# Two heads' experts chosen ahead of the others, and their first rows requested during the last query job

**Profile.** One profiled execution on the slowest core, in us unless ns is written; L12 is line 12 of the kernel. 1 busy time (PEld: TensorE's weight loads), 2 busy tenths in 40 slices (PEclk: granted clock), 3 DMA queues, 4 the chain that ended last, 5 costly groups with the idle time before them and its releaser, 6 DMA issues.

```text
span 3072.2 us, 32067 instructions
## 1 busy us (share of the span) xinstructions
PE 2738.2 (89%) x12706; PEld 1960.4 (64%) x12706; DVE 1676.7 (55%) x2506; ACT 842.7 (27%) x1233; POOL 672.0 (22%) x647
## 2 busy tenths in 40 slices
PE   8999999999999999978998778787787897777789
PEld 8999899988999887877798233333333333333347
DVE  5444555544555554444566688755555555555555
ACT  4444544433444444314453000000000100000023
POOL 0000000000000000000001555565544555455410
PEclk9999999999999999978999888899999999999999
DMA  7555555555555556442253999999999999999984
GB/s 242 165 165 165 172 182 181 187 195 192 183 188 183 188 181 208 152 122 69 91 184 127 421 422 422 418 422 422 422 422 415 421 422 421 422 422 422 422 326 148
DMA packets 229983, 839.78 MB, mean 273 GB/s; under 512 B 16215, under 2 KB 23731, under 8 KB 163812
## 3 DMA queue, kind: packets, MB, share of 16 engines
q0 software_dynamic: 73728, 536.90, 42.1%
q1 hardware_dynamic: 155084, 298.44, 29.5%
q10 hardware_dynamic: 1048, 2.70, 0.2%
HBM read 835.86 MB, written 2.13 MB: 273 GB/s over the span
## 4 chain that ended last, share of the span: by engine, by line
PE 63%; DMA 21%; DVE 7%; POOL 4%; issue 3%; ACT 1%; ACTq 0%; POOLq 0%; DVEq 0%
DMA vrows<-in_peer_u,idxc 17%; PE bank L1973 9%; PE bank L1559 8%; PE bank L1561 8%; PE bank L1562 8%; PE bank L1581 7%; PE bank L1583 7%; PE bank L1585 7%; DMA big<-in_peer_u,idxc 4%; DVE vrows L1436 3%; POOL idxc L2090 1%; POOL vrows L2099 1%; PE bank L1905 1%; PE bank L1906 1%; PE bank L1907 1%
## 5 line engine op out<-in xcount | busy, mean ns | idle before, releaser
L893 DVE TENSOR_TENSOR wl<-raw,wh 128x1024 fp32r<-128x1024 f32 (+1 forms) x544 | 653.2, 1210 | 709.1 <-ACT wh L511 708.5
L511 ACT CAST wh<-raw 128x1024 fp32r<-128x1024 f32 (+1 forms) x544 | 560.7, 1037 | 745.2 <-PE bank L1562 374.3
L1581 PE MATMUL bank<-Ah,wh 128*128 128x256 f32 x1792 | 508.7, 284 | 0.0
L1583 PE MATMUL bank<-Al,wh 128*128 128x256 f32 x1792 | 507.3, 283 | 0.0
L1585 PE MATMUL bank<-Ah,wl 128*128 128x256 f32 x1792 | 507.2, 283 | 0.0
L1436 DVE CUSTOM_DVE_ANT_0 big<-big,tmp 128x2048 f32<-128x2048 f32 x128 | 288.3, 2290 | 252.1 <-DMA big<-in_peer_u,idxc 252.1
L1436 DVE CUSTOM_DVE_ANT_0 vrows<-vrows,tmp 128x2048 f32<-128x2048 f32 x128 | 288.2, 2289 | 232.7 <-DMA vrows<-in_peer_u,idxc 232.6
L791 ACT ACTIVATE hgel<-hcur,rstd 128x2 f32<-128x2 f32 x128 | 37.8, 295 | 1215.3 <-DVE hcur L1436 1215.3
L1581 PEld LDWEIGHTS bank<-Ah,wh 128*128 128x128 f32 x1792 | 344.2, 192 | 0.4 <-issue 0.2
L1583 PEld LDWEIGHTS bank<-Al,wh 128*128 128x128 f32 x1792 | 344.3, 192 | 0.1
L1585 PEld LDWEIGHTS bank<-Ah,wl 128*128 128x128 f32 x1792 | 344.2, 192 | 0.0
(11 more groups left out here) (301 smaller groups left out, 3804.3 us busy)
## 6 DMA issues: line engine op xcount, KB each, us to landing
raw<-in_mlp_w SPq DMA_DIRECT2D x128, 1024.0 KB, 5.2
raw<-in_sb_w_qkv SPq DMA_DIRECT2D x48, 1024.0 KB, 5.1
raw<-in_w_in SPq DMA_DIRECT2D x28, 1024.0 KB, 5.0
raw<-in_sb_w_o SPq DMA_DIRECT2D x16, 1024.0 KB, 5.1
raw<-in_w_out SPq DMA_DIRECT2D x16, 1024.0 KB, 5.2
raw<-in_peer_w_q SPq DMA_DIRECT2D x16, 1024.0 KB, 5.1
raw<-in_ple_w_gate SPq DMA_DIRECT2D x16, 1024.0 KB, 5.3
tmp<-line SPq DMA_DIRECT2D x4, 768.0 KB, 7.1
```

What stands on the lines that cost most here:

```text
L511: nc.scalar.copy(whv[hq % 4][:, :, 0:width], raw_half[hq][:, :, 0:width]).then_inc(hi_done, 1)
L893: V_.tensor_tensor(wlv[hq % 4][:, :, 0:width], raw_half[hq][:, :, 0:width], whf[hq % 4][:, :, 0:width], ALU.subtract).then_inc(split_done, 1)
L1581: nc.tensor.matmul(o, whv[s][:, c, bs_], xh[:, kc, :], start=kc == 0 and b % 2 == 0, stop=False, skip_group_check=True)
L1583: nc.tensor.matmul(o, whv[s][:, c, bs_], xl[:, kc, :], start=False, stop=False, skip_group_check=True)
```

**Timings so far.**

| what | before |
|---|---|
| median of 3 runs (lowest to highest) | 3073.9 us (3073.87 to 3074.68) |
| profiled execution, its span | 3074.07 us, 3072.2 us |
| granted TensorE clock over the span | 0.953 |
| indirect row transfers | 73728 packets, 536.90 MB, 42.1% of the span of 16 DMA engines |
| all other large transfers | 155084 packets, 298.44 MB, 29.5% |
| VectorE dots of rows, 128x2048 each | 2290 ns each |
| chain that ended last, by engine | PE 63%, DMA 21%, DVE 7%, POOL 4%, issue 3%, ACT 1% |

**Task.**

```python
qp = (xt @ w_q).reshape(T, PEER_HEADS, 2, PEER_QUERY_DIM // 2).astype(jnp.float32)
scores = jnp.einsum('thpd,hpkd->thpk', qp, sub_keys.astype(jnp.float32))
s_top, i_top = lax.top_k(scores, PEER_TOPK)
cand_s = (s_top[:, :, 0, :, None] + s_top[:, :, 1, None, :]).reshape(T, PEER_HEADS, n_cand)
cand_i = (i_top[:, :, 0, :, None] * PEER_N_KEYS + i_top[:, :, 1, None, :]).reshape(T, PEER_HEADS, n_cand)
best_s, best_pos = lax.top_k(cand_s, PEER_TOPK)
idx = jnp.take_along_axis(cand_i, best_pos, axis=-1)
g = jax.nn.softmax(best_s, axis=-1).astype(xn.dtype)
...
h = jax.nn.gelu(jnp.einsum('td,thkd->thk', xc, u_tab[ic]), approximate=False)
return jnp.einsum('thk,thkd->td', gc * h, v_tab[ic])
```

**Patch.** The experts of heads 0 and 1 alone are chosen first, in pieces between the splits of the third query job; heads 2 and 3 become a block of their own, chosen in the row loop from a copy of their scores (`scr_b`). GpSimd requests the four `u` tiles of groups 0 and 1 as soon as heads 0 and 1 have their expert numbers, and the four `v` tiles of these groups when the halves of the last job's raw weights that they overwrite have been split. Groups 2 and 3 are requested when TensorE has ended the last job. VectorE does the dots of groups 0 and 1 after all the splits of the last job. Some tiles lie elsewhere, so that the early ones don't meet live data. The helpers take a block (half, first head, heads) instead of a half and a pair index; what they compute for a head is unchanged, and that part of the diff is left out.

```diff
-        early = (v3(big, 8192, 4, P), v3(big, 8704, HH, 256), v3(big, 9728, HH, 256), v3(big, 10752, SH, TOPK))
+        early = (v3(big, 8192, 4, P), v3(big, 8704, 2, 256), v3(big, 9216, 2, 256), v3(big, 9728, 2 * TOPK, TOPK))
+        scr_b = v3(best, 3584, 4, P)
+        blocks = ((0, 0, 2), (0, 2, 2), (0, 4, 4), (1, 0, 4), (1, 4, 4))
         late = (v3(best, 0, 4, P), v3(best, 512, HH, 256), v3(best, 1536, HH, 256), v3(best, 2560, SH, TOPK))
...
-        ubuf = [rows_in(big, (0, 1)), rows_in(big, (2, 6)), rows_in(vrows, (4, 5)), rows_in(vrows, (6, 7))]
-        vbuf = [rows_in(vrows, (0, 1)), rows_in(vrows, (2, 3)), rows_in(big, (3, 4)), rows_in(big, (5, 7))]
+        ubuf = [rows_in(big, (6, 7)), rows_in(big, (5, 4)), rows_in(vrows, (4, 5)), rows_in(vrows, (6, 7))]
+        vbuf = [rows_in(vrows, (0, 1)), rows_in(vrows, (2, 3)), rows_in(big, (0, 1)), rows_in(big, (2, 3))]
...
+            def best_weights(block):
+
+                act.wait_ge(best_shift, block + 1)
+                m, h0, nh = blocks[block]
+                nc.scalar.activation(bv[:, 0:nh], bv[:, 0:nh], ACT.Exp, scale=rstd[:, m:m + 1]).then_inc(best_exp, 1)
...
+                if j == 3:
+                    best_weights(0)
...
+            nc.scalar.copy(scr_b, scm[0][1]).then_inc(scm_moved, 1)
             nc.scalar.copy(eacc[:, 3072:4096], big[:, 5120:6144]).then_inc(scm_moved, 1)
             for m in range(MT):
                 nc.scalar.copy(scr[1 + m][0], scm2[m]).then_inc(scm_moved, 1)
             take_scores(3, [scr[1 + m][1] for m in range(MT)])
...
-            best_weights(0)
             for i in range(per // 2):
                 for g in range(GROUPS):
                     gelus(0, i, g)
                     step = GROUPS * i + g
-                    if step in (10, 18, 26):
-                        best_weights((step - 2) // 8)
+                    if step in (6, 14, 22, 30):
+                        best_weights((step + 2) // 8)
...
-            first(J_WQ + 2)
-            second(J_WQ + 2)
-            wait_aux_evac(dve, X["psc"] + 2)
-            best_keys(0, 4, scm[0][1], early[0])
-            conv(J_WQ + 3, 0)
-            conv(J_WQ + 3, 1)
-            pair_sums(0, 0, early[1])
-            conv(J_WQ + 3, 2)
-            conv(J_WQ + 3, 3)
-            conv(J_WQ + 3, 4)
-            first_pairs(early[1], early[2])
-            conv(J_WQ + 3, 5)
-            second_pairs(early[2])
-            conv(J_WQ + 3, 6)
-            pair_keys(0, ALU.logical_shift_right, 4, i1, early[3])
-            conv(J_WQ + 3, 7)
-            pair_keys(1, ALU.bitwise_and, 15, i2, early[3])
-            expert_numbers(0, 0)
-            expert_weights(0, 0)
+            conv(J_WQ + 2, 0)
+            conv(J_WQ + 2, 1)
+            pair_sums(0, early[1])
+            conv(J_WQ + 2, 2)
+            first_pairs(0, early[1], early[2])
+            conv(J_WQ + 2, 3)
+            second_pairs(0, early[2])
+            conv(J_WQ + 2, 4)
+            pair_keys(0, 0, ALU.logical_shift_right, 4, i1, early[3])
+            conv(J_WQ + 2, 5)
+            pair_keys(0, 1, ALU.bitwise_and, 15, i2, early[3])
+            expert_numbers(0)
+            conv(J_WQ + 2, 6)
+            conv(J_WQ + 2, 7)
...
+            first(J_WQ + 3)
+            second(J_WQ + 3)
+            expert_weights(0)
+            dots(0, 0, 0)
+            dots(0, 0, 1)
+            weights(0, 0, 0)
+            weights(0, 0, 1)
+            dve.wait_ge(scm_moved, 1)
+            route(0)
             for i in range(per // 2):
                 for g in range(GROUPS):
-                    dots(0, i, g)
-                    if g:
-                        weights(0, i, g - 1)
                     step = GROUPS * i + g
-                    if step == 4:
-                        dve.wait_ge(scm_moved, 3)
+                    if step >= 2:
+                        dots(0, i, g)
+                        if g and step > 2:
+                            weights(0, i, g - 1)
+                    if step == 8:
+                        dve.wait_ge(scm_moved, 4)
                         wait_aux_evac(dve, X["psc"] + 6)
                         wait_aux_evac(dve, X["psc"] + 7)
-                    if 4 <= step < 28:
-                        route(step + 4)
+                    if step >= 1:
+                        route(step)
                 weights(0, i, GROUPS - 1)
...
-            pool.wait_ge(parts_used, used(J_WQ + 3))
             per = SLOTS // (GROUPS * EG)
-            for g in range(GROUPS):
-                pool.sem_inc(v_done[g], EG)
 
...
             pool.wait_ge(idx_ready, 1)
-            pool.wait_ge(scm_moved, 3)
+            for g in range(2):
+                take_experts(0, 0, g)
+                rows_u(g)
+            for g in range(2):
+                pool.wait_ge(split_done, 8 * J_GATE + 4 * g + 4)
+                rows_v(g)
+            pool.wait_ge(parts_used, used(J_WQ + 3))
+            for g in range(GROUPS):
+                pool.sem_inc(v_done[g], EG)
+            for g in range(2, GROUPS):
+                take_experts(0, 0, g)
+                rows_u(g)
             wait_aux_evac(pool, X["psc"] + 6)
             wait_aux_evac(pool, X["psc"] + 7)
-            for g in range(GROUPS):
-                take_experts(0, 0, g)
-                rows_u(g)
-                rows_v(g)
+            rows_v(2)
+            pool.wait_ge(scm_moved, 4)
+            rows_v(3)
 
             def more_rows(m, i):
                 for g in range(GROUPS):
                     rows_u(g)
                     rows_v(g)
 
-            with pool.Fori(1, per // 2) as i:
+            with pool.Fori(1, per // 4) as i:
                 more_rows(0, i)
             pool.wait_ge(idx_ready, 2)
+            with pool.Fori(per // 4, per // 2) as i:
+                more_rows(0, i)
+            pool.wait_ge(idx_ready, 3)
             with pool.Fori(per // 2, per) as i:
                 more_rows(0, i)
-            pool.wait_ge(idx_ready, 3)
+            pool.wait_ge(idx_ready, 4)
             with pool.Fori(0, per // 2) as i:
                 more_rows(1, i)
-            pool.wait_ge(idx_ready, 4)
+            pool.wait_ge(idx_ready, 5)
```

More of the change, by code:

```diff
@@ L781, in _ @@
             take_scores(3, [scr[1 + m][1] for m in range(MT)])
-            def best_weights(block):
-                act.wait_ge(best_shift, block + 1)
-                nc.scalar.activation(bv, bv, ACT.Exp, scale=rstd[:, block // 2:block // 2 + 1]).then_inc(best_exp, 1)
             def gelus(m, i, g):
@@ L1302, in best_keys, with pair_sums @@
                 link(last)
[L1304 to L1308, removed]
+            def pair_sums(block, cand):
+                m, h0, nh = blocks[block]
+                tf = topf[:, 0:2 * nh, :]
+                link(V_.tensor_copy(tf, topi[m][:, 2 * h0:2 * (h0 + nh), :]))
+                t4 = topv[m][:, 2 * h0:2 * (h0 + nh), :].rearrange("p (h b) k -> p h b k", b=2)
+                for h in range(nh):
                     last = V_.tensor_tensor(cand[:, h, :].rearrange("p (i j) -> p i j", i=TOPK),
@@ L1312, in pair_sums, with first_pairs @@
                 link(last)
-                for h in range(HH):
+                for h in range(nh):
                     last = V_.max(bv[:, h, 0:8], cand[:, h, :])
                 link(last)
-            def first_pairs(cand, candw):
-                for h in range(HH):
+            def first_pairs(block, cand, candw):
+                nh = blocks[block][2]
+                for h in range(nh):
                     V_.max_index(bp[:, h, 0:8], bv[:, h, 0:8], cand[:, h, :])
-                for h in range(HH):
+                for h in range(nh):
@@ L1322, in first_pairs, with second_pairs @@
                     last = V_.match_replace(candw[:, h, :], bv[:, h, 0:8], cand[:, h, :], -3e38)
                 link(last)
-            def second_pairs(candw):
-                for h in range(HH):
+            def second_pairs(block, candw):
+                nh = blocks[block][2]
+                for h in range(nh):
                     last = V_.max(bv[:, h, 8:16], candw[:, h, :])
                 link(last)
-                for h in range(HH):
+                for h in range(nh):
                     last = V_.max_index(bp[:, h, 8:16], bv[:, h, 8:16], candw[:, h, :])
@@ L1332, in second_pairs, with pair_keys @@
                 link(last)
[L1334 to L1342, removed]
+            def pair_keys(block, part, op, arg, res, oh):
+                nh = blocks[block][2]
+                ns = nh * TOPK
+                f4 = topf[:, 0:2 * nh, :].rearrange("p (h b) k -> p h b k", b=2)
+                link(V_.tensor_scalar(pq[:, 0:nh], bp[:, 0:nh], arg, None, op))
+                link(V_.tensor_copy(pf[:, 0:ns], pq[:, 0:nh, :].rearrange("p h k -> p (h k)")))
+                link(V_.tensor_tensor(oh[:, 0:ns], pf[:, 0:ns].unsqueeze(2).broadcast_to((P, ns, TOPK)),
+                                      iota16.unsqueeze(1).broadcast_to((P, ns, TOPK)), ALU.is_equal))
```

(59 more changed lines are left out.)

**Effect.** Faster: a run takes 0.73% less time than it did.

The changed kernel took 3052.3 us (median of 4 runs, 3048.62 to 3056.01), against 3073.89 us for the kernel before (4 runs, 3072.42 to 3074.68). The ratio is 0.9927 with a 95% interval of 0.9915 to 0.9938, so it is 21.6 us or 0.7% faster.

A forecast was written before the change was run, and what follows sets the result against it. TensorE was taken to bound the query jobs and DMA the row loop; 19.9 us for early tiles and about 4 us for earlier requests, together 24 us, gave 3051 us, 8 times in 10 between 3047 and 3060 us.

The forecast's parts named there:

- What bounds the kernel: Query jobs and row loop: TensorE the bound up to 1660 us, DMA from the first row request on, nearly idle between.
- The size of the early bytes: Idle DMA stretch before the row loop: eight tiles, 8.39 MB at 421 GB/s, fit there and save 19.9 us.
- Groups 2 and 3 at the job's end instead of behind its scores: End of the last query job: requesting these groups without waiting for the scores starts them about 4 us earlier.
- Together 24 us: Row loop: sum of the early tiles' 19.9 us and about 4 us from requesting groups 2 and 3 earlier.
- A gap behind the eight requests of groups 2 and 3: Start of the row loop: requests last to about 1694 us, group 0 again near 1688 us; at most 1 or 2 us lost.
- The experts' numbers: Third query job: with heads 0 and 1 chosen alone, their numbers should be there near 1632 us.
- The way to slower: Third job and loop: late weights starve TensorE, late heads 2 and 3 cost about 40 us; about 3090 us, slower 0.03.
- the pipeline's filling: Start of the row sums: rival claiming the gain is TensorE's 18.32 us without rows, now hidden; no chance given.

**Why the prediction was right, and where a step missed.**

The main cause of the measured gain of 21.6 us is that eight tiles of rows, 8.39 MB, cross DMA in a stretch in which it was idle. The row loop behind is bound by DMA at 421 GB/s, so it ends earlier by the time those bytes take. With the same kernel but no row requested before the last job's end, the loop was 19.00 us longer (1286.83 us against 1267.83 us from the job's end to the dots of the last group) and the kernel took 3071.0 us against 3052.3 us.

- What bounds the kernel: the prediction said TensorE up to the end of the last query job and DMA from the first row request behind it on. Both held. TensorE stays busy 10.00 of 10 us with the early rows in flight, and DMA's share is 1.00 or more in the windows from 1680 us on.
- The size of the early bytes: 19.9 us was forecast from 8.39 MB at 421 GB/s, 19.00 us was measured. With four tiles early about half of it was left, whichever four: the loop took 1276.0 us with the `u` tiles of two groups and 1276.7 us with the `u` and `v` tiles of one, against 1286.8 us with none and 1267.8 us with eight.
- Groups 2 and 3 at the job's end instead of behind its scores: about 4 us was forecast. Without early rows, the shorter choice and requests that start 3.81 us earlier shortened the loop by 3.69 us; with early rows, holding these groups back for the scores again cost 4.53 us.
- Together 24 us was forecast for the loop, and 22.69 us was measured. Of the difference the early tiles have 0.9 us and the earlier requests 0.3 us; it wasn't followed further.
- A gap behind the eight requests of groups 2 and 3: the prediction allowed 1 or 2 us, and had group 0 requested again near 1688 us, 17 us behind the job's end, since a group's sum would take about 3.4 us. The time of a sum was too small by a factor of two. In the changed kernel two groups take 13.90 us at full clock, so 6.95 us each, and group 0 is requested again 19.77 us behind the job's end. A group is eight products (two tiles in four pieces of 512 columns), and each product has two records in the trace: the 32 records in one row are two groups, not four, and 3.4 us is what eight records take. The miss cost no time that the trace shows, because DMA still had rows queued: its share is 1.00 and 1.01 in the windows from 1680 to 1700 us, at 401 and 425 GB/s. That was luck in part. By the 19.9 us forecast for eight tiles, the rows requested from 1675.78 us on last to about 1696 us (an estimate), and the next request came at 1693.89 us, so some 2 us of the 6 us of slack were left.
- The experts' numbers were expected near 1632 us and came at 1638 us; 2.8 us of that are a delay of the changed kernel's trace that arose before anything of the change ran. The rest was harmless, as the last early rows had landed when the last job ended: DMA's share is 0.00 from 1674 to 1676 us.
- The way to slower, TensorE starved by late weights and the loop a turn behind because heads 2 and 3 come late, didn't occur. The early rows did delay weights: the last 1 MB of them took 14.1 us from its issue to landing, against 5.1 us before. But TensorE didn't wait for it: from the start of the first job's scores to the last job's end both traces take 68.7 us (1671.31 - 1602.57 and 1674.12 - 1605.39). And the loop never ran short of requests for want of expert numbers, as DMA's share is 1.01 from 1690 to 2900 us.
- The rival that the gain would be the pipeline's filling, TensorE's 18.32 us of waiting for its first rows, has nearly the same size as the early bytes and looks as good in the two traces. With only the `u` tiles early TensorE started its sums 11.57 us behind the job's end, as in the changed kernel, and the loop still lost 8.19 us. With all eight tiles early but groups 2 and 3 held back, TensorE started as early and waited only 1.01 us behind that, and the loop lost 4.53 us. So the rival falls.

The forecast of 3051 us lies 1.3 us from the median of 3052.3 us, which is less than the changed kernel's own scatter from 3048.6 to 3056.0 us.

The Trainium skill, in "DMA: Bandwidth & Descriptors", section "Specifications", gives about 358 GB/s as the limit of one core's HBM, half of a stack's 716 GB/s, and 435 GB/s as that of the fabric. By 358 GB/s the eight tiles would be worth 23.4 us, an estimate from that page. The trace differs: the loop of this one core reads its rows from HBM at 421 GB/s over a window of 460 us, above the 358 and below the 435, and the runs show 19.00 us, so the measurement decides here.

**What to carry to other kernels.**

When a stage is bound by DMA and the stage ahead of it leaves DMA idle, count the bytes that can be moved ahead: in this kernel the end moved by about those bytes at the rate of the later stage, whichever buffers they filled. The early bytes must not hold up the stage ahead, and the requests behind them must follow at once: a start 4.02 us later cost 4.53 us here. A consumer's idle time at the start of such a stage is not the gain, even when it has the same size; advance half of the bytes and see which of the two the time follows. Where the scatter of whole runs is as large as the effect, measure in the traces from an event just ahead of the change to one just behind it.

**What the runs showed of the hardware.**

TensorE's clock sets part of the scatter, in pieces of a few microseconds outside the stretch that was changed. The windows of the last sums of rows, first of the kernel before, then of the changed one (the last three columns are the granted clock, the DMA share and GB/s):

```profile
2967.44:2974.58 7.14, 7.14 (x17) 3.31 (x18) 2.41 (x3) 3.98 (x4) 0.00 (x0) 1.00 1.08 382
```

```profile
2947.56:2956.40 8.84, 8.84 (x17) 3.88 (x18) 2.42 (x3) 3.98 (x4) 0.00 (x0) 0.81 1.04 369
```

The same 16 records, the eight products of the last group, took 7.12 us at a granted clock of 1.00 and 8.82 us at 0.81, a mean over parts at the 2.4 and the 1.2 GHz level. TensorE had idled 2.76 and 2.80 us just ahead of them, so the idle time right before doesn't tell the two apart. From the last group's first dot to the copy of the sums it was 12.75 us before, 12.75 us with no row early, 12.76 us with only the four `u` tiles early, and 14.45 us in the changed kernel, 14.22 us with only one group's tiles early and 14.45 us with all eight early and groups 2 and 3 held back.

The 2.81 us by which the changed kernel's trace came late to the job's end arose in the attention stage, within 20 us. The windows from 1400 to 1420 us, first of the kernel before, then of the changed one (the first pair of numbers behind the length is TensorE's busy time and its instructions):

```profile
1400.00:1420.00 20.00, 19.50 (x89) 16.47 (x89) 4.31 (x15) 4.66 (x15) 0.00 (x0) 0.75 0.00 0
```

```profile
1400.00:1420.00 20.00, 19.50 (x76) 16.45 (x76) 3.53 (x11) 4.19 (x13) 0.00 (x0) 0.60 0.00 0
```

ScalarE copies the same two results out of PSUM at 1400.86 and 1420.53 us before, and at 1400.97 and 1423.42 us in the changed kernel: its trace is 0.11 us late at the first copy and 2.89 us late at the second. TensorE is busy just as long in both windows, but at a granted clock of 0.75 before and 0.60 in the changed kernel. That is worth 20.00 x 0.15 = 3.0 us of full clock, an estimate from these windows and near the 2.78 us that were lost. So the clock is the likely cause of this delay; no run tested it, and what lowered the clock there stays open.

The early rows and the last job's weights also shared DMA: from 1640 to 1650 us, at 344 GB/s together, the last 1 MB of weights needed 14.1 us to land instead of 5.1 us, and TensorE still stayed busy 10.00 of 10 us.
